# Reordering the routing of the last two tiles, with filler matmuls and an earlier store, in a fused hybrid encoder layer

**Trace summary.** The page is one execution under the profiler, slowest core; times in us unless marked ns, Lnnn a source line. Parts: engine busy times, 40 slices in busy tenths (PEclk is TensorE's granted clock), DMA queues, the critical chain, the costliest instruction groups (busy, mean ns, idle before and its releaser), DMA issues.

```text
span 521.1 us, 7055 instructions
## 1 busy us (share of the span) xinstructions
PE 468.7 (90%) x2479; PEld 368.4 (71%) x2479; DVE 335.5 (64%) x659; ACT 231.1 (44%) x446; POOL 106.3 (20%) x168
## 2 busy tenths in 40 slices
PE   6999899999999999999999887999999999999400
PEld 5879798877996777778887675776766776676100
DVE  4876515676585357766574687797478567765176
ACT  6664711563356447224132234556367366444021
POOL 5157001111000000001000333030322322312144
PEclk9999999999999999999999957999999999999955
DMA  8804404004008500610110967999899899800295
GB/s 304 191 12 164 170 0 162 0 1 162 1 1 220 160 13 2 181 42 0 42 62 1 346 259 299 419 413 374 340 364 380 353 356 376 336 28 25 71 333 187
DMA packets 33100, 93.15 MB, mean 179 GB/s; under 512 B 10248, under 2 KB 13456, under 8 KB 26928
## 3 DMA queue, kind: packets, MB, share of 16 engines
q1 hardware_dynamic: 27728, 82.81, 43.9%
q0 software_dynamic: 5344, 9.97, 5.3%
HBM read 88.38 MB, written 13.89 MB: 196 GB/s over the span
## 4 chain that ended last, share of the span: by engine, by line
PE 72%; DVE 11%; DMA 7%; ACT 4%; issue 3%; SPq 1%; POOL 1%; POOLq 0%; ACTq 0%; DVEq 0%
PE ps L2047 11%; PE ps L1724 7%; PE ps L1726 7%; PE ps L1725 7%; PE ps L2067 5%; PE ps L2069 5%; PE ps L2068 5%; PE ps L1936 3%; PE ps L1938 3%; PE ps L1937 3%; DMA pair<-y_pairs 2%; DMA h_rows<-s_buf 2%; PE ps L2028 2%; PE ps L1879 1%; PE ps L1876 1%
## 5 line engine op out<-in xcount | busy, mean ns | idle before, releaser
L1589 DVE TENSOR_TENSOR gu_lo<-we_gu,gu_hi 128x1024 fp32r<-128x1024 f32 x64 | 74.8, 1221 | 2.3 <-ACT gu_hi L1001 0.8
L1001 ACT ACTIVATE gu_hi<-we_gu 128x1024 fp32r<-128x1024 f32 x64 | 63.2, 1054 | 0.0
L2047 PE MATMUL ps<-we_d,hhT 128*128 128x512 f32 x128 | 56.9, 592 | 0.0
L2067 PE MATMUL ps<-gu_hi,xT_hi 128*128 128x512 f32 x128 | 52.9, 413 | 2.3 <-DVE xT_lo L1583 2.3
L2069 PE MATMUL ps<-gu_hi,xT_lo 128*128 128x512 f32 x128 | 50.7, 396 | 0.0
L2068 PE MATMUL ps<-gu_lo,xT_hi 128*128 128x512 f32 x128 | 50.6, 395 | 0.0
L1724 PE MATMUL ps<-hT_hi,w_hi 128*128 128x288 f32 x160 | 48.5, 303 | 1.6 <-DVE w_lo_q L1100 0.8
L2047 PEld LDWEIGHTS ps<-we_d,hhT 128*128 128x128 f32 x128 | 23.4, 191 | 24.9 <-issue 24.9
L1724 PE MATMUL ps<-w_hi,hT_hi 128*128 128x512 f32 x96 | 38.9, 406 | 0.3 <-DVE w_lo L1103 0.3
L1725 PE MATMUL ps<-w_lo,hT_hi 128*128 128x512 f32 x96 | 37.4, 390 | 0.0
L1046 ACT ACTIVATE sg<-ps 128x256 f32<-128x256 f32 x16 | 6.2, 385 | 62.6 <-PE ps L2069 57.4
(11 more groups left out here) (388 smaller groups left out, 1093.6 us busy)
## 6 DMA issues: line engine op xcount, KB each, us to landing
we_gu<-in_w_gate SPq DMA_DIRECT2D x16, 1024.0 KB, 8.1
we_gu<-in_w_up SPq DMA_DIRECT2D x16, 1024.0 KB, 13.7
we_d<-in_w_down SPq DMA_DIRECT2D x16, 1024.0 KB, 12.8
ring<-in_w_in SPq DMA_DIRECT2D x4, 2048.0 KB, 7.6
pair<-y_pairs SPq DMA_DIRECT2D x8, 512.0 KB, 7.7
ring<-in_w_in SPq DMA_DIRECT2D x3, 1024.0 KB, 8.2
x_first<-in_x_p SPq DMA_DIRECT2D x4, 512.0 KB, 9.8
x<-in_x_p SPq DMA_DIRECT2D x4, 512.0 KB, 3.8
```

The costliest lines, as they stand in the source:

```text
L1001: act.activation(gu_hi[slot % 2][:, :, 2 * q:2 * q + 2, :], we_gu[slot][:, :, 2 * q:2 * q + 2, :], ACT.Copy).then_inc(gu_hi_done, 1)
L1589: dve.tensor_tensor(gu_lo[slot][:, :, 2 * q:2 * q + 2, :], we_gu[slot][:, :, 2 * q:2 * q + 2, :], gu_hi[slot % 2][:, :, 2 * q:2 * q + 2, : ...
L2047: last = pe.matmul(bank(4 + 2 * (slot % 2) + half), hhT[:, slot % 2, f, :], we_d[slot][:, f, 512 * half:512 * half + 512], start=f == 0, s ...
L2067: pe.matmul(bank(0), xT_hi[:, c, :], gu_h[:, :, c, :], start=c == 0, stop=False)
```

**Old kernel.**

- median of 3 runs: 523.09 us (522.9 to 525.26)
- profiled execution: 522.9 us, span 521.1 us
- PE busy: 468.7 us (90%)
- DVE, ACT, POOL busy: 335.5, 231.1, 106.3 us
- granted clock, 285 to 295 us: 1.00
- granted clock, 295 to 325 us: 0.66
- granted clock, 325 to 390 us: 1.00
- x load, 512 KB, issue to landing: 3.8 us
- state_s store, 256 KB, issue to landing: 7.7 us
- DMA rate in the slices of 284 to 330 us that are full: about 415 GB/s

**Task.**

```python
def layer(x, k_hist, v_hist, s0, pos0, lb, norm1_g, w_in, attn_sink, hgrn_norm_g, w_o,
          norm2_g, w_rg, b_rg, w_re, b_re, w_gate, w_up, w_down):
    h = rmsnorm(x, norm1_g)
    proj = h @ w_in
    qa, ka, va, qb, fb, ib, gb = jnp.split(proj, [o1, o2, o3, o4, o5, o6], axis=-1)
    att, k_new, v_new = swa_sink_attention(...)      # window 128, chunks of 64
    rec, s_new = hgrn2(qb, fb, ib, gb, lb, hgrn_norm_g, s0)   # f = lb + (1-lb)*sigmoid(fb)
    x = x + jnp.concatenate([att, rec], axis=-1) @ w_o
    x = x + hier_moe(rmsnorm(x, norm2_g), w_rg, b_rg, w_re, b_re, w_gate, w_up, w_down)
    return x, k_new, v_new, s_new

def hier_moe(h, ...):
    # top-1 group, then top-2 experts inside it
    for e in range(N_EXPERTS):
        y = (jax.nn.silu(h @ w_gate[e]) * (h @ w_up[e])) @ w_down[e]
        out = out + gates[..., e:e + 1] * y.astype(f32)
```

**Modification.**

- SyncE stores h2 of tile 3 and the sample's state, and waits until the states have landed, before it issues the weights of experts 0 and 1.
- VectorE makes the gate of tile 3 before the addition that completes tile 4's projection, not after the second K projection.
- ScalarE copies tile 3's transposed h2 before it takes part in tile 4's output.
- VectorE works on h2 of tile 3 ahead of the marks, and on the logits and the pick of tile 3 before tile 4's second half is added.
- PE: tile 4's output projection is cut into three parts, with the transpose of tile 3, the ranks of tiles 0 to 2 and the router of tile 3 between them; slot products are moved forward; small matmuls whose results nobody reads (`stay_busy`) stand at five places, and 14 of them replace 16 of another kind.

```diff
@@ SyncE
+            store_h2(PROMPT_TILES - 1)
+            sp.wait_ge(state_ready, 2 * PROMPT_TILES + 1)
+            sp.dma_start(io["state_s"]..., St[0]...).then_inc(out_stored, 16)
-            sp.wait_ge(out_stored, 16 * 3)
+            sp.wait_ge(out_stored, 16 * 4)
             sp.wait_ge(v_stored, 32)
             sp.wait_ge(k_stored, 32)
             sp.wait_ge(rec_taken, NT)
             expert(0, 0, 0, 2)
-            store_h2(PROMPT_TILES - 1)
-            sp.wait_ge(state_ready, 2 * PROMPT_TILES + 1)
-            sp.dma_start(io["state_s"]..., St[0]...).then_inc(out_stored, 16)
             expert(1, 1, 0, 2)
             expert(0, 0, 2, 3)
             expert(1, 1, 2, 3)
             store_h2(NT - 1)
-            sp.wait_ge(out_stored, 16 * 4)
@@ ScalarE
             second_norm(NT - 2)
+            h2T_half(NT - 2)
             for half in range(2):
...
-            h2T_half(NT - 2)
             second_norm(NT - 1)
@@ VectorE, early
             gate_f(2)
+            gate_f(3)
             add_half(halved[0])
...
                 if groups[n][:2] == ("k", 1):
-                    gate_f(NT - 2)
                     gate_f(NT - 1)
                     low(2, 0, KC)
@@ VectorE, routing
             mix_low(NT - 1)
+            make_h2(NT - 2)
             for t in range(NT - 2):
                 mark_blocks(t)
-            mark_slots(0)
-            make_h2(NT - 2)
+            h2T_half(NT - 2)
             add_out(NT - 1, 0)
-            add_out(NT - 1, 1)
-            h2T_half(NT - 2)
-            mark_slots(1)
-            make_h2(NT - 1)
+            for t in range(NT - 2):
+                mark_slots(t)
             take_logits(NT - 2)
-            mark_slots(2)
-            h2T_half(NT - 1)
             pick(NT - 2)
             mark_blocks(NT - 2)
+            add_out(NT - 1, 1)
+            make_h2(NT - 1)
+            mark_slots(NT - 2)
+            h2T_half(NT - 1)
             take_logits(NT - 1)
             pick(NT - 1)
             mark_blocks(NT - 1)
-            mark_slots(NT - 2)
             mark_slots(NT - 1)
@@ PE
             turn_rec(NT - 1)
+            out_part(NT - 1, 0, 6)
+            turn_h2(NT - 2)
+            out_part(NT - 1, 6, 10)
             pe.wait_ge(picks_ready, NT - 2)
             for t in range(NT - 2):
                 if t:
                     rank_before(t)
                 rank_own(t)
-            out_part(NT - 1, 0, 2 * KC)
-            turn_h2(NT - 2)
             route(NT - 2)
-            turn_h2(NT - 1)
-            route(NT - 1)
-            for t in range(NT - 3):
+            out_part(NT - 1, 10, 2 * KC)
+            for t in range(NT - 2):
                 slots_of(t)
             pe.wait_ge(picks_ready, NT - 1)
             rank_before(NT - 2)
             rank_own(NT - 2)
+            stay_busy(10, 3)
+            turn_h2(NT - 1)
+            stay_busy(2, 3)
+            route(NT - 1)
+            slots_of(NT - 2)
+
             rank_before(NT - 1)
+            stay_busy(5, 3)
             pe.wait_ge(picks_ready, NT)
             rank_own(NT - 1)
...
-            for t in range(NT - 3, NT):
-                slots_of(t)
+            stay_busy(3, 3)
+            slots_of(NT - 1)
...
-            for _ in range(16):
-                pe.matmul(ps[:, 3, 0:2 * P], decay_m[:, 0, :], decay_m[:, :, :], start=True, stop=True)
+            stay_busy(14, 3)
             pe.wait_ge(gathered[0], 16)
```

More of the change, by code:

```diff
@@ L555, in _ @@
                          St[2 * PROMPT_TILES % 3].rearrange("k (h v) -> k h v", h=BH)).then_inc(out_stored, 16)
-            sp.wait_ge(out_stored, 16 * 3)
+            store_h2(PROMPT_TILES - 1)
+            sp.wait_ge(state_ready, 2 * PROMPT_TILES + 1)
+            sp.dma_start(io["state_s"].rearrange("h k v -> k h v"),
+                         St[0].rearrange("k (h v) -> k h v", h=BH)).then_inc(out_stored, 16)
+            sp.wait_ge(out_stored, 16 * 4)
             sp.wait_ge(v_stored, 32)
@@ L560, in _ @@
             expert(0, 0, 0, 2)
-            store_h2(PROMPT_TILES - 1)
-            sp.wait_ge(state_ready, 2 * PROMPT_TILES + 1)
-            sp.dma_start(io["state_s"].rearrange("h k v -> k h v"),
-                         St[0].rearrange("k (h v) -> k h v", h=BH)).then_inc(out_stored, 16)
             expert(1, 1, 0, 2)
```

**Outcome.** The edit cost 1.1% of the run time.

| | before | after |
|---|---|---|
| median | 523.86 us (522.9 to 525.26, 4 runs) | 529.87 us (528.35 to 530.29, 4 runs) |
| ratio to before | | 1.0107, 95% interval 1.0074 to 1.0142 |
| timed again beside before, on another occasion | 524.93 us (17 runs) | 529.31 us (6 runs), ratio 1.0086 (1.0069 to 1.0102) |
| span of the profiled execution | 521.1 us | 529.7 us |

The changed kernel is about 1% slower, by 4.4 us in the closer measurement (529.31 - 524.93) and by 6.0 us in the first.

The account below looks back on a forecast made before the run. Bounds: early, the chain of waits through VectorE; late, the last tile's h2 store and the slot table. Sum 523.1 - 0.6 (early gate) + 1.8 (VectorE's chain to hh) = 524.3 us; predicted 524.0, range 520.8 to 526.6.

Parts of the forecast that it names:

- The gate of tile 3, made earlier: Early, on VectorE: moving this gate forward takes it off the chain, PE loses about 1.1 us, net gain about 0.6 us.
- The last store lands hardly later than before: Late, last tile's h2 store: behind 6 MB of weights draining near 309 us at 415 GB/s, it lands about 311.
- The start of the weights: SyncE issues expert weights only when the states have landed, about 293 us, instead of from 286.08 us.
- The table near 311.5 us: Routing: last tile's projection ends about 4.2 us later, so the slot table moves from 307.86 to near 311.5 us.
- VectorE's chain to hh 1.8 us later: After the table VectorE splits the first weights (4.62 us), making its chain up to hh about 1.8 us later.
- The busy matmuls may hold the clock up: Filler matmuls may keep PE's clock up, saving PE time where PE isn't last; full clock through the routing: 520.5 us.
- The strongest way to be slower: State store takes 7.7 us, not some 4; weights drain near 313, gather 3.5 us later: 526.5 us. Slower by over 0.5%: 0.22.

**Why the prediction was wrong.**

The forecast was 524.0 us with a range up to 526.6, within half a per cent of before. The time was 529.87 us, ratio 1.0107, and 529.31 us against 524.93 us when measured again. The sum gave 524.3 us, and 524.0 was named. The sum started from 523.1 us for the kernel before, which measured 524.93 us (17 runs) and 525.3 us (31 runs) later, so some 2 us of the distance between 524.0 us and the measured times lie in that start and not in the change.

In what follows the new order is that of PE and VectorE: the last tile's output projection is cut in three, with the transpose and router of tile 3 and the ranks of tiles 0 to 2 between the parts. The fillers are the matmuls whose results nobody reads.

**Main cause.** Both inputs of the first gather, the slot table and the last stored rows, come later, and the first expert with them. Counted from the first matmul of the last tile's output projection, the table is ready after 28.3 us instead of 21.7, the last store lands after 28.6 us instead of 23.9, and the first expert's hh, its activated product on VectorE, comes after 44.3 us instead of 40.4. In a second trace of the changed kernel hh came after 44.1 us. These 3.7 to 3.9 us are most of the 4.4 us that were lost in the closer measurement. In both traces of the changed kernel the table is what counts: in the first VectorE is busy without a gap from the table to hh, and in the second the gather waited for the table, as the store had landed 0.8 us before it. The store is hardly better. With the 20 fillers among the router's and the rank's work left out, the table was ready 25.3 us after that matmul, but the last store landed after 27.1 us, and hh was still at 44.2. With the weights issued early again and the fillers kept, the store landed after 22.2 us, but the table was ready only after 27.9 us, and hh was at 44.1. So each of the two is enough for the delay in the traces. In the times one half alone is shown: with the late weights, the early gate and the old order of PE and VectorE the kernel took 527.73 us, ratio 1.0042 (1.002 to 1.0064), 2.75 us more than with the early gate alone. The other half, the new order with its fillers and early weights, is at 1.0026 (0.9993 to 1.0059), which isn't clear of noise.

- **The gate of tile 3, made earlier: right in the trace.** Forecast: 0.6 us gained, after 1.1 us lost on PE for the bank of the second K projection. The trace shows PE waiting 1.23 us and the last logarithm 0.49 us earlier. With the gate moved alone the last tile's output projection started 0.4 us earlier, and the kernel took 524.98 us against 525.3 us, ratio 0.9987 (0.9959 to 1.0016), which can't be told from nothing.
- **The last store lands hardly later than before: wrong.** The start of the weights was forecast well: the state store landed in 3.2 us, and the weights were issued 6.2 us later than before, counted from the last tile's output projection. The step that failed is "they drain near 309, and the last store lands about 311". I divided 6 MB by 415 GB/s (15 us) and added too little behind it. The two loads of the final norm's gain (256 KB each) and the 256 KB of the store itself pass in the same stretch, and after the full rate had ended, near 313.7 us, the store took until 317.5 us to land. With the late weights as the only change beside the gate, the landing came 2.9 us later than before and the gather 2.9 us later.
- **The table near 311.5 us: wrong in size.** That is 25.4 us after the start of the last tile's output projection; it was 28.3 us, 6.6 later than before. The terms can be read from the traces. The new order makes the projection's end later: with the 20 fillers left out, in an execution where the clock held over it, its second half was added 11.4 us after the start instead of 7.6. These 3.8 us were forecast as 4.2, and that table, at 25.3 us, is the forecast one. Then come two terms that I put at nothing. Eight matmuls of the projection ran at half clock, 0.43 us each instead of 0.23, and its second half was added after 13.0 us, 1.6 later than at full clock. The same is so in four of the five traces with the new order, and in none of the three with the old order. And the fillers: from the second half to the table it took 15.3 us (15.0 in the second trace), where without the 20 fillers it took 13.9 and 14.0 and before 14.1. So they cost 0.9 to 1.4 us. That is less than the length of the eight that stand on the chain (2.32 and 1.58 us at half clock), since for part of it VectorE was still at work on what PE needed: the pick of the last tile was done only at 312.1 us, and the rank that needed it started at 313.4 instead.
- **VectorE's chain to hh 1.8 us later: right mechanism, size 3.9.** The split of the first weights stands behind the table, as forecast: in the trace it started at 318.7 us, straight behind the table's last steps, and VectorE had no gap from there to hh at 333.2 us, where before it had stood idle for 2.1 us until the gathered rows came. That idle time took up part of the table's 6.6 us; the rest is the 3.9. This term of the sum is the one that was mis-sized, and the table and the landing are why.
- **The busy matmuls may hold the clock up: not in the changed kernel's traces.** The granted clock was 0.50 in 314 to 321 us of one and 0.50 in 310 to 315 us of the other. In some executions of the kernel with fillers and early weights it seems to have held, by the mean clock alone: three at 0.964 took 522.4 to 522.8 us, at a level with the fastest of before (523.0 us on that occasion, at 0.953). Even these are not clearly faster than before. The changed kernel, which issues the weights late, had no such execution in its eleven.
- **The strongest way to be slower** was named as 7.7 us for the state store, 526.5 us in all. That didn't happen (3.2 us), and the time came out above even that figure: the gather came 4.6 us later than before, counted from the last tile's output projection, and not 3.5, for the reasons above.

The traces also show where the rest of an execution's time lies. From hh to the end it is 194.2 to 195.0 us in seven of the eight traces, and 196.5 in the first of the changed kernel, whose clock was 0.66 in 335 to 340 us. The start of the last tile's output projection is at 286.1 us before and 285.7 with the gate moved alone, and 1.4 to 3.1 us later than before in all six traces of the other kernels, each of which has spells of a lower clock before it. The trace of the changed kernel has them where PE is busy without a break and where its instructions are unchanged: the granted clock was 0.66 in 235 to 240 us and in 260 to 265 us. A second trace of the same kernel was at full clock there and had such a spell between 276 and 286 us instead. The kernel with only the late weights and the early gate has one between 255 and 265 us, where its instructions are those of the kernel with the gate alone. So they come and go with the execution. Whether the change makes them more frequent stays open: the two traces without a spell are each of the fastest or nearly the fastest execution of their kernel. The first comparison shows 1.6 us more than the second (6.0 against 4.4 us), and one such spell costs as much.

What stays open: with the 20 fillers left out the kernel was some 2.5 us faster than the changed kernel by its ratios, and its trace shows no gain up to hh. Whether the clock in executions that were not traced makes the difference wasn't shown. Nor was an execution with a clock of 0.964 traced, so where its 6 us are gained is read only from the mean clock.

**What to carry to other kernels.**

Where two inputs gate one step, count the time of both: a change that delays both hides each of the causes, and undoing one of them alone shows little. Before a small store is sent ahead of large loads, add up everything that passes the queues until the last store behind them has landed, not only the loads. A filler matmul belongs where PE waits anyway; placed between a result and the instruction that needs it, it costs what of its length isn't hidden by another engine's work, and that length doubles when the clock is down (2.32 us for five fillers at half clock, 2.48 us for ten at full clock).

**What the runs showed of the hardware.**

The windows view of the changed kernel, one trace (start:end us, length, busy us of PE, PEld, DVE, ACT and POOL, granted clock, DMA share, GB/s):

```profile
235.00:240.00 5.00, 5.00 (x24) 4.33 (x24) 2.76 (x11) 1.02 (x8) 1.22 (x2) 0.66 0.00 0
260.00:265.00 5.00, 5.00 (x17) 3.94 (x17) 3.61 (x16) 0.00 (x0) 0.72 (x1) 0.66 0.00 0
...
312.00:314.00 2.00, 2.00 (x10) 1.74 (x9) 0.35 (x3) 0.00 (x0) 0.00 (x0) 0.50 0.89 352
314.00:316.00 2.00, 2.00 (x9) 1.93 (x10) 0.77 (x3) 0.00 (x0) 0.00 (x0) 0.50 0.07 29
316.00:318.00 2.00, 2.00 (x9) 1.74 (x9) 0.78 (x7) 0.00 (x0) 0.00 (x0) 0.50 0.04 14
```

The kernel before in the first of these stretches:

```profile
235.00:240.00 5.00, 5.00 (x33) 4.34 (x31) 2.37 (x10) 1.14 (x8) 1.22 (x2) 1.00 0.00 0
```

And the second trace of the changed kernel:

```profile
255.00:265.00 10.00, 10.00 (x68) 8.29 (x68) 5.06 (x19) 2.63 (x11) 1.22 (x2) 1.00 0.00 0
276.00:286.00 10.00, 10.00 (x49) 7.52 (x49) 3.03 (x16) 1.12 (x8) 1.20 (x2) 0.83 0.00 0
```

- PE counted as busy all the time doesn't keep the full clock. Before the spell at 260 us the changed kernel ran the recurrent sums (128 columns or fewer) and the 16 narrow router matmuls (20 columns, 1.89 us); before the spell at 236 us the same kinds of matmul. The kernel before ran the same instructions some 1.2 us earlier at full clock. In a spell the 512-column matmuls went from 0.23 us to 0.43 us from start to start, the levels of 2.4 and 1.2 GHz. The Trainium skill ("TensorE: Matmul & The Clock Gate", section "Part 1: The HAM clock gate") says that the window in which the hardware watches activity is free-running, and that the same kernel therefore starts with other counts of slow matmuls from run to run. The two traces of the changed kernel differ in a like way, though in the middle of the kernel (0.66 in 260 to 265 us of one, 1.00 in 255 to 265 us of the other).
- One kernel can have a time spread of 7 us with nothing changed: 522.41 to 529.59 us for the new order with early weights, falling roughly as the mean granted clock rises (0.949 to 0.964). It is no rule for every kernel: the changed kernel took 530.07 us at 0.957 and 528.35 at 0.948.
- A stretch of loads has a tail. In 314 to 316 us DMA moved 29 GB/s and in 316 to 318 us 14 GB/s, after 352 GB/s just before, and the 256 KB store landed only at its end. Where the weights had been issued some 6 us earlier, and most of them had passed when the store was issued, it took 4.5 us. The Trainium skill ("DMA: Bandwidth & Descriptors", section "Queues, rings and completion order") says that on each DMA engine descriptors are consumed in ring order and that the semaphore's write lands only after the earlier writes of that engine; the 10.8 and 14.35 us of a store behind 6 MB of weights agree.
